# Reordering ScalarE, VectorE and the load queue where the up-projection of a gated MLP hands over to the down-projection

## The diff under test

On the load queue (SyncE), the loads of the down weights of group 1 no longer stand ahead of the last two activation stores and of the load of `pT_raw`. In the loop, iteration `g` now first loads the weights of group `g + 1`, then waits for the activations of group `g`, then loads those of `g + 2`; before, it loaded the weights of `g + 2` last. On ScalarE, the copy of product 6 (`keep_s2`) comes after the conversion of the activations of group 0 and of the first weight slot, with a wait for product 3 ahead of that slot, and the conversion of the activations of group 1 comes after both SiLUs. On VectorE, within down group 0, the convolution and gate of the last unit come ahead of the low parts of the activations of group 1.

```diff
@@ sync
                 for t in range(TT):
                     sp.dma_start(h[:, t, :], h_spill[t]).then_inc(h_loaded[t // 2], 16)
-                for n in range(2):
-                    load_down(D0 + 2 + n, 0, 0, 1, n)
                 for j in (1, 0):
                     store_act(0, 0, UNITS - 1, j)
 
                 sp.dma_start(pT_raw[:, :, :], tiled(p_cols[ds(L, 1)])).then_inc(s_p_loaded, 16)
                 def down_loads(i, c, gs):
                     for g in gs:
+                        for n in range(2):
+                            load_down(D0 + 2 * g + 2 + n, 2 * c, i, i * c + (g + 1), n)
+
                         sp.wait_ge(s_act_ready, L * PAIRS + i * (2 * c) + (2 * g + 2 + C_ACT))
                         settled(sp)
                         if g + 2 < FFN_GROUPS:
                             load_act(i, c, g + 2)
-                            for n in range(2):
-                                load_down(D0 + 2 * g + 4 + n, 2 * c, i, i * c + (g + 2), n)
@@ scalar
                 unit_high(0, 0, last, 7)
+                act_high(0, 0, 0)
+                act.wait_ge(s_u_done, L * PRODUCTS + product_number(last, 3))
+                high(D0)
                 keep_s2(0, 0, last)
-                act_high(0, 0, 0)
-                high(D0)
                 tap(0, 0, last, 1)
                 copy_c21(0, 0, last)
                 act.wait_ge(s_u_done, L * PRODUCTS + PRODUCTS)
                 high(D0 + 1)
-                act_high(0, 0, 1)
                 tap(0, 0, last, 0)
                 silu(0, 0, last, 1)
                 silu(0, 0, last, 0)
+                act_high(0, 0, 1)
@@ vector
                 down_group(0, 0, 0,
-                           {1: lambda: act_low(0, 0, 1, 0), 3: lambda: act_low(0, 0, 1, 1),
-                            5: lambda: conv(0, 0, last, 1)},
-                           {0: lambda: gate(0, 0, last, 1), 2: lambda: conv(0, 0, last, 0),
-                            5: lambda: gate(0, 0, last, 0)})
+                           {1: lambda: conv(0, 0, last, 1), 4: lambda: gate(0, 0, last, 1),
+                            6: lambda: conv(0, 0, last, 0)},
+                           {0: lambda: gate(0, 0, last, 0), 2: lambda: act_low(0, 0, 1, 0),
+                            4: lambda: act_low(0, 0, 1, 1)})
```

## The program it belongs to

```python
def conv_gated_mlp(x, w_up, conv_w, conv_b, w_down):
    s = x.shape[1]
    h = x @ w_up
    hp = jnp.pad(h, ((0, 0), (CONV_W - 1, 0), (0, 0)))
    hc = conv_b + hp[:, 0:s] * conv_w[0]
    for j in range(1, CONV_W):
        hc = hc + hp[:, j:j + s] * conv_w[j]
    a, g = jnp.split(hc, 2, axis=-1)
    return (jax.nn.silu(g) * a) @ w_down

for i in range(DEPTH):
    ...
    h = h + conv_gated_mlp(rmsnorm(h, ffn_norm[i]), w_up[i], conv_w[i], conv_b[i], w_down[i])
    gate = jax.nn.sigmoid(rmsnorm(h, ple_norm[i]) @ w_ple_gate[i])
    h = h + (p[i] @ w_ple_proj[i]) * gate
```

## Baseline

| | us |
|---|---|
| median of 3 runs | 2731.82 |
| lowest, highest | 2730.17, 2738.72 |
| profiled execution: device time | 2738.72 |
| profiled execution: span in the profile | 2736.9 |
| TensorE (PE) busy | 2641.2 (97%) |
| VectorE (DVE) busy | 1380.2 (50%) |
| ScalarE (ACT) busy | 1227.4 (45%) |
| GpSimd (POOL) busy | 1324.8 (48%) |

### One profiled run, no edit

The page is one execution under the profiler, slowest core; times in us unless marked ns, Lnnn a source line. Parts: engine busy times, 40 slices in busy tenths (PEclk is TensorE's granted clock), DMA queues, the critical chain, the costliest instruction groups (busy, mean ns, idle before and its releaser), DMA issues.

```text
span 2736.9 us, 42325 instructions
## 1 busy us (share of the span) xinstructions
PE 2641.2 (97%) x13568; PEld 2264.3 (83%) x13568; DVE 1380.2 (50%) x1955; ACT 1227.4 (45%) x2046; POOL 1324.8 (48%) x831
## 2 busy tenths in 40 slices
PE   8999999989999999999999999998899999999999
PEld 8998988768888878877799989887688888788777
DVE  3114673276665665563321156733765655665633
ACT  4336773355555532113243377633555555311132
POOL 3454221289999942221124532213899999422221
PEclk9999999999999999999999999899999999999999
DMA  4111000302222243211111100003122222532112
GB/s 151 46 50 30 26 9 17 123 31 77 92 77 84 69 188 104 102 67 39 36 47 46 50 23 22 9 19 120 39 69 92 77 84 75 197 103 94 61 39 85
DMA packets 105060, 189.46 MB, mean 69 GB/s; under 512 B 6224, under 2 KB 63952, under 8 KB 104944
## 3 DMA queue, kind: packets, MB, share of 16 engines
q1 hardware_dynamic: 104352, 185.57, 20.2%
q0 software_dynamic: 592, 2.46, 0.3%
HBM read 152.31 MB, written 38.06 MB: 70 GB/s over the span
## 4 chain that ended last, share of the span: by engine, by line
PE 88%; issue 5%; DVE 3%; POOL 2%; ACT 1%; DMA 0%; DVEq 0%; SPq 0%; ACTq 0%; POOLq 0%
PE ps L1689 15%; PE ps L1691 15%; PE ps L1690 15%; PE ps L1912 9%; PE ps L1909 9%; PE ps L1911 9%; PE ps L1825 5%; PE ps L1778 3%; PE ps L1806 3%; PE ps L1755 2%; PE ps L1663 2%; POOL ring_four L772 1%; POOL w_hl L651 1%; DVE x_four L1514 1%; DMA h<-in_x 0%
## 5 line engine op out<-in xcount | busy, mean ns | idle before, releaser
L651 POOL TENSOR_TENSOR w_hl<-w_raw,w_hl 128x1024 fp32r<-128x1024 f32 x128 | 310.3, 2425 | 1012.3 <-ACT w_hl L822 1012.3
L822 ACT ACTIVATE w_hl<-w_raw 128x1024 fp32r<-128x1024 f32 x128 | 135.7, 1060 | 801.7 <-PE ps L1691 797.2
L1689 PE MATMUL ps<-w_hl,xT 128*128 128x384 f32 (+1 forms) x1280 | 461.7, 361 | 0.3
L1690 PE MATMUL ps<-w_hl,xT 128*128 128x384 f32 (+1 forms) x1280 | 461.1, 360 | 0.0
L1691 PE MATMUL ps<-w_hl,xT 128*128 128x384 f32 (+1 forms) x1280 | 461.1, 360 | 0.0
L1592 DVE TENSOR_TENSOR h<-ps,h 128x512 f32<-128x512 f32 x352 | 240.9, 690 | 196.8 <-PE ps L1691 196.7
L1689 PE MATMUL ps<-w_hl,act 128*128 128x512 f32 x704 | 278.5, 396 | 3.8 <-POOL w_hl L651 3.3
L1691 PE MATMUL ps<-w_hl,act 128*128 128x512 f32 x704 | 278.1, 395 | 0.0
L1690 PE MATMUL ps<-w_hl,act 128*128 128x512 f32 x704 | 278.1, 395 | 0.0
L1689 PEld LDWEIGHTS ps<-w_hl,xT 128*128 128x128 f32 x1280 | 240.1, 188 | 24.9 <-DVE xT L1289 1.4
L1691 PEld LDWEIGHTS ps<-w_hl,xT 128*128 128x128 f32 x1280 | 240.1, 188 | 23.6
(11 more groups left out here) (182 smaller groups left out, 5935.0 us busy)
## 6 DMA issues: line engine op xcount, KB each, us to landing
raw_a<-in_w_up SPq DMA_DIRECT2D x22, 1024.0 KB, 5.5
raw_g<-in_w_up SPq DMA_DIRECT2D x22, 1024.0 KB, 5.1
act_rows<-hc_a SPq DMA_DIRECT2D x44, 512.0 KB, 2.7
w_raw<-in_w_down SPq DMA_DIRECT2D x44, 512.0 KB, 4.2
act_raw<-act_rows SPq DMA_DIRECT2D x44, 512.0 KB, 5.9
w_raw<-in_w_qkv SPq DMA_DIRECT2D x48, 384.0 KB, 3.2
w_raw<-in_w_o SPq DMA_DIRECT2D x16, 512.0 KB, 3.9
h_spill<-h SPq DMA_DIRECT2D x16, 512.0 KB, 2.7
```

The lines of the kernel that those rows point to most:

```text
L651: nc.gpsimd.tensor_tensor(w_hl[:, slot % 2, 1, :], w_raw[:, slot % 2, :], w_hl[:, slot % 2, 0, :].bitcast(F), ALU.subtract) \
L822: nc.scalar.activation(w_hl[:, slot % 2, 0, :], w_raw[:, slot % 2, :], ACT.Copy) \
L1689: nc.tensor.matmul(dst, lhs[:, k, 0, cols], wh, start=first, stop=False)
L1690: nc.tensor.matmul(dst, lhs[:, k, 0, cols], wl, start=False, stop=False)
```

## Measured

Run time went up by 0.66%.

| | before | changed kernel |
|---|---|---|
| median, five runs each | 2734.29 us | 2754.40 us |
| lowest to highest | 2730.17 to 2738.72 | 2751.76 to 2761.62 |
| span of the profiled execution | 2736.9 us | 2748.2 us |
| TensorE busy | 2641.2 us | 2641.6 us |

The ratio is 1.0066, 95% interval 1.0046 to 1.0086: the change costs about 18 us. The ratio rests on 14 runs of the changed kernel, of which the table shows five; the medians of the table are 20.1 us apart. TensorE does the same work; it waits more, and does a part of the work at half clock.

The account below looks back on a forecast made before the run. The prediction took TensorE to bound this stretch. Per layer it summed 5.2 us of later start of group 1 and 1.25 us of slower clock, 2 x (5.2 + 1.25) = 13 us on 2731.8; it predicted 2744 us, range 2736 to 2752.

Parts of the forecast that it names:

- both changes of order delay TensorE, once per layer: End of up-projection and start of down group 1: later copy and later weight loads make TensorE wait, 5.2 us per layer.
- the copy ends near 990.0 and product 7 starts there: End of up-projection: copy of product 6 follows two conversions, so product 7 starts near 990.0 instead of 985.95.
- product 4 starts near 993.7: After product 7 (matmuls 2.8 us, combination about 0.9): product 4 starts near 993.7 instead of 991.16, 2.5 us lost.
- the weights land near 1021.3 and group 1 starts near 1025: Start of down group 1: weights behind stores and pT_raw; start near 1025 instead of 1019.80, 5.2 us per layer, 2.5 included.
- the clock costs 1 to 1.5 us more per layer: Matmuls after longer idles: pace stretched from 0.23 to 0.43 us apart, estimated at 1 to 1.5 us more per layer.
- The sum: Whole kernel, both layers: 2 x (5.2 + 1.25) = 13 us on 2731.8, about 2744.5.
- the later groups load far enough ahead: Down groups after group 1: their loads come far enough ahead, so no loss was added for them.
- the idle of 1.66 us which earlier SiLUs would save is not saved: Start of down group 1: the 1.66 us of TensorE idle that earlier SiLUs would have saved is not saved.

## Afterwards

### Why the direction was right and the size too small

**The main cause.** The weights of down group 1 are loaded behind the last two activation stores and a load of 1 MB, and these stores wait for VectorE's last gate. So the weights are issued at 1016.9 us of the execution and reach ScalarE at 1024.1, while TensorE is done with group 0 at about 1021.8; it idles 5.94 us and then runs twelve matmuls at half clock. The two handovers, each taken from ScalarE's copy of product 1 in the last unit to its conversion of the first weight slot of group 2, lost 18.5 us in both layers together. With only these loads back in their old place the kernel took 2738.3 us, ratio 1.0025, and the handovers lost 3.5 us. The second cause is the copy of product 6 behind two conversions on ScalarE: with only the copy back, the kernel took 2745.8 us, ratio 1.0042, and the handovers lost 11.8 us.

**That both changes of order delay TensorE, once per layer: right.** The forecast named the two waits that would grow, and both did: 0.77 to 4.89 us ahead of product 7, and 1.66 to 5.94 us ahead of group 1. It also said that the idle ahead of product 4 would shrink, and it went from 2.15 to 0.87 us.

**That the copy ends near 990.0 and product 7 starts there: right.** It ended at 989.91, and product 7 started at 989.96.

**That product 4 starts near 993.7: wrong, it started at 996.32.** The forecast took 2.8 us for the twelve matmuls of product 7, the pace at full clock, though it had just given TensorE an idle of nearly 5 us ahead of them. They took 5.3 us at a granted clock of 0.50. With 19 matmuls without use filling the idle, the same twelve ran at a granted clock of 1.00, at the same DMA load. The loss was in part given back: product 4, which ran at half clock in the kernel before (4.4 us), took 2.9 us, and group 0 started 3.6 us late (999.22 against 995.60) instead of the forecast 2.5.

**That the weights land near 1021.3 and group 1 starts near 1025: wrong, ScalarE had them at 1024.1, and it started at 1027.73.** From the issue of the second store to the landing the forecast had 7.0 us (1014.3 to 1021.3), for the store, `pT_raw` and half a megabyte of weights; it took 9.0 us. This term was sized from the 5.8 us of `pT_raw` in the kernel before, and in the changed kernel `pT_raw` took 7.0 us from its issue at 1015.64; the weights, issued at 1016.89, took 7.2 us. The other 0.8 us are the second store, which was issued at 1015.1 instead of 1014.3: group 0 had started at 999.22 instead of the forecast 998.1, and the gates go with TensorE's tiles.

```profile
1015.10 0.34 SPq L542 DMA_DIRECT2D act_rows<-hc_a  x1
```

The Trainium skill, page "DMA: Bandwidth & Descriptors", section "Queues, rings and completion order", says that each DMA engine takes the descriptors of one ring in the order of the ring. The trace agrees as far as it goes: with the weights issued ahead of `pT_raw` they came 2.9 us earlier against the work around them.

**That the clock costs 1 to 1.5 us more per layer: wrong, 3.3 us in the first layer and 2.1 in the second.** The term was estimated from one slow patch of the kernel before. It names no slow stretch at the start of group 1, which also comes after a long idle: twelve matmuls at 0.43 us in the first layer and six in the second. The Trainium skill, page "TensorE: Matmul & The Clock Gate", section "What's actually happening", says that the throttled clock is the default and that activity lifts it; the run with the 19 added matmuls agrees, with a granted clock of 1.00 where it was 0.50.

**The sum.** The forecast was 2 x (5.2 + 1.25) = 13 us, on 2731.8 us (which makes 2744.8; 2744.5 was written and 2744 forecast), and the kernel took 2754.4 us. In the same terms the idles made 7.1 us and the clock 3.3 us in the first layer, 5.9 and 2.1 us in the second: 18.4 us. So the idles made 13.0 us against 10.4, and the clock 5.4 us against 2.5: both terms were too small, the clock by more than a factor of two. The kernel before also measured 2734.3 us over five runs and not the 2731.8 us that the sum was added to.

**That the later groups load far enough ahead: right.** From the conversion for group 2 in the second layer to the end, both kernels take about 340.1 us.

**That the idle of 1.66 us which earlier SiLUs would save is not saved: right for the change as a whole.** With both other parts undone, the order of SiLU, gate and convolution alone shortened the handovers by 1.8 and 1.9 us in the one profiled execution; over all runs the ratio was 0.9990 (0.9977 to 1.0003), which does not show a gain for certain. By the profile the change has one good part that its other two hide.

### What to carry to other kernels

A queue or an engine with a fixed order is a chain of promises: before something is put behind another item, ask what that item waits for. Here the loads had been issued from 12.6 us after ScalarE's copy of product 1, long before their use. Behind the stores they came to wait for a gate on VectorE, and their issue moved to the moment when ScalarE could have converted them, so that the 5.7 us from issue to use lay open; the megabyte of `pT_raw` ahead of them added 2.9 us. And a new idle of TensorE is to be priced twice, once for itself and once for the matmuls at half clock behind it: here 13 us of idle brought 5.4 us more.

### What the runs showed of the hardware

- The half clock can set in some time behind an idle, when TensorE is already at work again. With the weights of group 1 loaded ahead of `pT_raw`, group 1 began after 3.29 us of idle at full pace, and fell to 0.43 us between matmuls 1.6 us later:

```profile
1026.99 0.39 PE L1691 MATMUL ps<-w_hl,act 128*128 128x512 f32 x1
1027.22 0.57 PE L1692 MATMUL ps<-w_hl,act 128*128 128x512 f32 x1
1027.59 0.63 PE L1690 MATMUL ps<-w_hl,act 128*128 128x512 f32 x1
1028.02 0.63 PE L1691 MATMUL ps<-w_hl,act 128*128 128x512 f32 x1
```

- Nearly the same idle costs differently from one layer to the next: after 5.94 us twelve matmuls of group 1 were slow, after 5.30 us six. In the kernel with 19 added matmuls ahead of product 7 it was nine after 5.74 us and twelve after 5.05 us. With 2.4 us saved at product 7 in each layer, this accounts for its gain of 3.0 us in one layer and 1.2 us in the other. What decides the number of slow matmuls stays open.
- Two loads of 512 KB issued together at 1016.89 in the changed kernel reached ScalarE within 1.3 us of each other, at 1024.12 and 1025.42. Whether the second of them delays the first was not tried.
